# State space stage: carried products from split states and C, with the chunk order of one group rearranged

### What is the reference?

```python
def step(state, inp):
    xc, dtc, lac, bc, cc = inp
    cum = jnp.cumsum(lac, axis=1)
    decay = jnp.exp(jnp.where(causal, cum[:, :, None] - cum[:, None], -jnp.inf))
    xdt = xc * dtc[..., None]
    cb = jnp.einsum('blgn,bsgn->blsg', cc, bc)
    y = jnp.einsum('blsgr,bsgrp->blgrp', cb[..., None] * decay, xdt)
    y = y + jnp.einsum('blgn,bgrpn->blgrp', cc, state) * jnp.exp(cum)[..., None]
    tail = jnp.exp(cum[:, -1:] - cum)
    state = (state * jnp.exp(cum[:, -1])[..., None, None]
             + jnp.einsum('bsgn,bsgrp->bgrpn', bc, xdt * tail[..., None]))
    return state, y
```

### What does the change do?

The states `stt` (three 128x512 tiles) and C (one 128x512 tile) of each group get a high part, made on ACT as an fp32r copy, and a low part, made on DVE as the difference. The carried product becomes three fp32r passes over them. That is, for each group, four more ACT copies and four more DVE subtractions of 128x512, placed as the diff shows. On PE the carried products stand apart from the intra products: chunk 0, which was computed between `project(g + 1, 2)` and `project(g + 1, 3)`, now comes after `project(g + 1, 3)`, and the carried products of chunks 0 and 1 come before their intra products. Both transposes of the output of group g-1 stand ahead of the state increments, into two banks, and the wait for their eviction moves from chunk 2 to the first z half. On DVE the collection of chunk 0 comes after the last taps.

```diff
@@ -176,7 +176,8 @@
...
          "c_made": ("w0_hi", 1), "xg_made": ("cu_edge", 1), "t_made": ("rb_one", 1), "t_hi": ("toe_mm", 2), "t_lo": ("y_ready", 8),
          "f_hi": ("x_in0", 16), "f_lo0": ("x_in1", 16), "f_lo1": ("x_in2", 16),
-         "gv_hi": ("vec_ready", 3), "kd_lo": ("vec_turned", 4), "gv_late": ("norm_in", 16), "att_lo": ("w0_in", 16)}
+         "gv_hi": ("vec_ready", 3), "kd_lo": ("vec_turned", 4), "gv_late": ("norm_in", 16), "att_lo": ("w0_in", 16),
+         "st_hi": ("pt_ready", 48), "st_lo": ("ho_ready", 8), "c_hi": ("pv", 8), "c_lo": ("v_ready", 16)}
@@ -304,7 +305,8 @@
...
                               ("ybuf", [P, NT * 256], F32), ("szs", [P, NT * 256], F32), ("back", V, F32),
                               ("dt", [P, 256], F32), ("ecum", [P, 256], F32), ("ncum", [P, 256], F32),
-                              ("dsk", [P, 32], F32), ("hcol", [P, 8], F32)])
+                              ("dsk", [P, 32], F32), ("hcol", [P, 8], F32),
+                              ("stHi", [P, 3 * SEQ], F32R), ("stLo", [P, 3 * SEQ], F32R), ("cHi", V, F32R), ("cLo", V, F32R)])
                 m_ssd.update(m_conv2)
@@ -605,7 +607,7 @@
...
         def sy_bank(g, e):
-            return bank[{(LAST_G - 1, 1): 3, (LAST_G, 1): 6}.get((g, e), 7)]
+            return bank[6 if (g, e) == (LAST_G, 1) else (7, 3)[e]]
@@ -1476,6 +1478,17 @@
...
                     copy(tile(m_ssd2["sHi"], k), tile(m["sY"], k), S("sy_hi"))
+                def c_high(g):
+
+                    act.wait_ge(S("xc_ready"), 4 * g + 4)
+                    copy(m["cHi"][:, :], conv_tile(g, 3), L("c_hi"))
+
+                def state_highs(g):
+
+                    for step in range(3):
+                        act.wait_ge(S("state_ready"), 3 * g + step + 1)
+                        copy(tile(m["stHi"], step), tile(m["stt"], step), L("st_hi"))
+
                 def group(g):
@@ -1497,6 +1510,7 @@
...
                         return
                     exponential(NT * g)
+                    c_high(g)
                     biased(NT * g + 1)
@@ -1507,8 +1521,10 @@
...
                     biased(NT * g + 2)
                     if g:
+                        state_highs(g)
                         unit_high(UNIT_OF["z", g])
                     else:
+                        state_highs(0)
                         tap_mid(1, 1)
@@ -2291,6 +2309,17 @@
...
                         dve.wait_ge(S("state_ready"), 3 * g + step + 1)
+                def c_low(g):
+
+                    dve.wait_ge(*late("c_hi", g + 1))
+                    tt(m["cLo"][:, :], conv_tile(g, 3), m["cHi"][:, :].bitcast(F32), ALU.subtract).then_inc(L("c_lo"), 1)
+
+                def state_lows(g):
+
+                    for step in range(3):
+                        dve.wait_ge(*late("st_hi", 3 * g + step + 1))
+                        tt(tile(m["stLo"], step), tile(m["stt"], step), tile(m["stHi"], step).bitcast(F32), ALU.subtract).then_inc(L("st_lo"), 1)
+
                 def collect(g, c):
@@ -2342,9 +2371,11 @@
...
                     least(n)
                     low(U_SSD_OUT)
+                    c_low(g)
                     states(g)
                     least(n + 1)
                     keep_z(g)
+                    state_lows(g)
                     for c in (2, 3):
@@ -2372,6 +2403,8 @@
...
                     tap_rest(1, 1)
                     least(2)
+                    c_low(0)
+                    state_lows(0)
                     tap_rest(1, 2)
@@ -2390,10 +2423,12 @@
...
                     taps(g + 1, 1)
                     least(n + 2)
+                    c_low(g)
+                    state_lows(g)
                     taps(g + 1, 2)
-                    collect(g, 0)
                     least(n + 3)
                     taps(g + 1, 3)
+                    collect(g, 0)
                     end_of_group(g)
@@ -3181,6 +3216,8 @@
...
                         unit(UNIT_OF["z", g])
                     if g < LAST_G:
+                        if g and hf == 0:
+                            pe.wait_ge(S("sy_kept"), 2 * g)
                         pe.wait_ge(*((S("ex_ready"), NT * g + 4) if hf else (S("sz_ready"), NT * g) if g else (S("tap_done"), 6)))
@@ -3264,37 +3301,44 @@
...
                     if g < LAST_G:
                         pe.wait_ge(S("cb_ready"), 2 * (g + 1) + 2)
-                        if e and g < LAST_G - 1:
-                            pe.wait_ge(S("sy_kept"), 2 * g + 1)
-                        elif e:
+                        if e:
                             pe.wait_ge(S("sz_ready"), NT * g + 2)
...
                     ins.then_inc(S("sy_turned"), 1)
-                def chunk_out(g, c):
-
-                    n = NT * g + c
+                def carried_out(g, c):
+
                     if c == 0:
-                        pe.wait_ge(S("state_ready"), 3 * g + 3)
+                        pe.wait_ge(*late("c_lo", g + 1))
+                        pe.wait_ge(*late("st_lo", 3 * g + 3))
                     if c == 2:
                         pe.wait_ge(*((S("tap_done"), 4 * g + (7 if g else 8)) if g < LAST_G else (S("z_kept"), 2)))
                         pe.wait_ge(S("cb_ready"), 2 * g + 2)
-                        if g:
+                        if g == LAST_G:
                             pe.wait_ge(S("sy_kept"), 2 * g)
...
                         step = 2 - c if d else c - 1
                         if 0 <= step < 3:
-                            pe.matmul(carried_bank(c, d), conv_tile(g, 3)[:, P * c:P * (c + 1)], m["stt"][:, SEQ * step + 256 * d:SEQ * step + 256 * d + 256],
-                                      start=True, stop=True)
+                            of, at = slice(P * c, P * (c + 1)), slice(SEQ * step + 256 * d, SEQ * step + 256 * d + 256)
+                            product(carried_bank(c, d), m["cHi"][:, of], m["cLo"][:, of], m["stHi"][:, at], m["stLo"][:, at], True, True)
+
+                def intra_out(g, c):
+
+                    n = NT * g + c
                     pe.wait_ge(S("mt_ready"), n + 1)
...
                                         start=True, stop=True)
                     ins.then_inc(S("y_mm"), 1)
+
+                def chunk_out(g, c):
+
+                    carried_out(g, c)
+                    intra_out(g, c)
@@ -3304,14 +3348,16 @@
...
                         project(g + 1, 0)
                         turn_out(g - 1, 0)
+                        turn_out(g - 1, 1)
                     increments(g)
                     if g:
                         project(g + 1, 1)
-                        turn_out(g - 1, 1)
                     project(g + 1, 2)
-                    chunk_out(g, 0)
                     project(g + 1, 3)
-                    chunk_out(g, 1)
+                    carried_out(g, 0)
+                    carried_out(g, 1)
+                    intra_out(g, 0)
+                    intra_out(g, 1)
                     z_half(g, 0)
```

### What does the profiler show before the change?

One profiled execution on the slowest core, in us unless ns is written; L12 is line 12 of the kernel. 1 busy time (PEld: TensorE's weight loads), 2 busy tenths in 40 slices (PEclk: granted clock), 3 DMA queues, 4 the chain that ended last, 5 costly groups with the idle time before them and its releaser, 6 DMA issues.

```text
span 2001.1 us, 28229 instructions
## 1 busy us (share of the span) xinstructions
PE 1983.9 (99%) x10748; PEld 1684.8 (84%) x10748; DVE 1104.2 (55%) x1604; ACT 960.0 (48%) x1641; POOL 1205.0 (60%) x955
## 2 busy tenths in 40 slices
PE   9999999999999999999999999999999999999998
PEld 7888899988888888899888788988897888787787
DVE  3184677642256546577732388777886136653321
ACT  4124444622244446355522387677776235654543
POOL 4445888875533325989865558878886443424342
PEclk9999999999999999999999999999999999999999
DMA  5233332333432212323333434343433331112131
GB/s 173 85 105 97 105 96 95 106 87 102 117 106 85 86 63 85 105 86 106 99 90 99 119 106 130 106 127 106 112 108 94 89 112 64 64 64 85 43 105 64
DMA packets 259575, 193.69 MB, mean 97 GB/s; under 512 B 9555, under 2 KB 247431, under 8 KB 259448
## 3 DMA queue, kind: packets, MB, share of 16 engines
q1 hardware_dynamic: 256188, 190.67, 31.9%
q10 hardware_dynamic: 3260, 1.28, 0.3%
HBM read 189.66 MB, written 2.27 MB: 96 GB/s over the span
## 4 chain that ended last, share of the span: by engine, by line
PE 57%; issue 22%; POOL 15%; ACT 2%; DVE 2%; DMA 0%; POOLq 0%; ACTq 0%; SPq 0%; DVEq 0%
POOL wlo L834 14%; PE bank L2689 12%; PE bank L2690 12%; PE bank L2691 12%; PE bank L2916 5%; PE bank L2915 5%; PE bank L2917 5%; PE bank L3295 1%; PE bank L3291 1%; PE bank L3259 1%; POOL f0aLo L870 1%; DVE xc L2240 1%; POOL wlo L903 0%; DVE xC L2240 0%; PE bank L3273 0%
## 5 line engine op out<-in xcount | busy, mean ns | idle before, releaser
L834 POOL TENSOR_TENSOR wlo<-raw,whi 128x512 fp32r<-128x512 f32 (+1 forms) x532 | 677.7, 1305 | 680.8 <-ACT whi L992 667.9
L992 ACT ACTIVATE whi<-raw 128x2048 fp32r<-128x2048 f32 (+1 forms) x131 | 233.1, 1779 | 306.3 <-PE bank L2691 297.6
L2689 PE MATMUL bank<-hHi,whi 128*128 128x512 f32 (+1 forms) x880 | 349.2, 397 | 1.0 <-DVE hLo L2590 0.9
L2691 PE MATMUL bank<-hHi,wlo 128*128 128x512 f32 (+1 forms) x880 | 341.4, 388 | 0.0
L2690 PE MATMUL bank<-hLo,whi 128*128 128x512 f32 (+1 forms) x880 | 341.2, 388 | 0.0
L2689 PE MATMUL bank<-whi,hHi 128*128 128x256 f32 (+1 forms) x640 | 214.8, 336 | 0.4 <-issue 0.3
L2691 PE MATMUL bank<-whi,hLo 128*128 128x256 f32 (+1 forms) x640 | 208.4, 326 | 0.0
L2690 PE MATMUL bank<-wlo,hHi 128*128 128x256 f32 (+1 forms) x640 | 208.3, 325 | 0.0
L855 POOL TENSOR_TENSOR wlo<-raw,whi 128x512 fp32r<-128x512 f32 x134 | 196.7, 1494 | 18.5 <-ACT whi L1159 18.5
L2689 PEld LDWEIGHTS bank<-hHi,whi 128*128 128x128 f32 x880 | 165.3, 188 | 38.5 <-issue 2.3
L2691 PEld LDWEIGHTS bank<-hHi,wlo 128*128 128x128 f32 x880 | 165.2, 188 | 34.5
(11 more groups left out here) (510 smaller groups left out, 4500.6 us busy)
## 6 DMA issues: line engine op xcount, KB each, us to landing
raw<-in_ssd_w_in SPq DMA_DIRECT2D x48, 512.0 KB, 5.0
raw<-in_ffn_w_gate SPq DMA_DIRECT2D x44, 512.0 KB, 4.8
raw<-in_ffn_w_up SPq DMA_DIRECT2D x44, 512.0 KB, 4.8
raw<-in_gla_w_in SPq DMA_DIRECT2D x40, 512.0 KB, 4.6
rows<-cums SPq DMA_DIRECT2D x64, 256.0 KB, 5.4
raw<-in_ffn_w_down SPq DMA_DIRECT2D x32, 384.0 KB, 3.6
raw<-in_attn_w_qkv SPq DMA_DIRECT2D x24, 512.0 KB, 4.7
raw<-in_conv_w_in SPq DMA_DIRECT2D x23, 512.0 KB, 4.4
```

The source lines that it names most:

```text
L834: ins = pool.tensor_tensor(wlo[s][:, part], raw[s][:, part], whi[s][:, part].bitcast(F32), ALU.subtract)
L992: act.activation(whi[s][:, 0:w], raw[s][:, 0:w], ACT.Copy).then_inc(w_hi, 1)
L2689: pe.matmul(dst, hi1, hi2, start=first, stop=False)
L2691: return pe.matmul(dst, lo1, hi2, start=False, stop=last)
```

### How long did it take before?

| | before |
|---|---|
| median of three runs | 2003.9 us |
| the profiled execution's own time | 2002.81 us |
| its span in the profile | 2001.1 us |
| PE busy | 1983.9 us (99%) |
| DVE busy | 1104.2 us (55%) |
| ACT busy | 960.0 us (48%) |
| POOL busy | 1205.0 us (60%) |
| carried products (L3291), all groups | 96 records, from 1187.5 to 1511.7 us |
| granted PE clock | 0.999 of full speed |

### Faster or slower?

Run time went up by 1.5%.

The changed kernel takes 2032.75 us (median of four runs, 2030.53 to 2036.46); the kernel before takes 2003.52 us beside it. The ratio is 1.0148 with a 95% interval of 1.0136 to 1.016: slower by 29 us. The forecast was 2003.3 us, no change.

The account below looks back on a forecast made before the run. PE was taken to bound the stage; about 4 us gained, less about 2 for bank waits and 2 for the last group's stall, came near zero, perhaps 0.5 us gained: 2003.3 us, range 1999.9 to 2006.0.

Parts of the forecast that it names:

- ACT's copies: High parts made on ACT: no term in the sum; delaying the weights' high parts and exponentials was named only towards about 2006 us.
- the price of a subtraction: Added DVE work in a middle group: about 3 us, costing nothing.
- the 4.4 us that DVE idled: DVE idle time before the last chunk of a middle group, 4.4 us, said to absorb the added DVE work.
- a stall of 2 to 3 us: Last group: low parts done at 1504.2, PE at chunk 0 about 1501.3; output projection's fillers may hide some.
- A split product: Carried product on PE, 0.36 us in place of 0.43; 48 of them save 3.4 us.
- The wait for the taps: Middle groups: PE reaches the fourth projection before its bank is free, 0.3 to 0.4 us each, about 2 us together.
- The count of returns from fp32 to split passes: On PE, one slow first pass after fp32 work fewer in each group but the last, 0.6 us gained.
- strongest way to slower: Bank waits and last group's stall come in full, ACT's high parts delay weights' high parts and exponentials: about 2006 us.

### Why was the prediction wrong?

The main cause of the 29 us is the 32 DVE subtractions that make the low parts: with them alone left out, the kernel took 2008.33 us in place of 2032.75. They do it in two ways, the price of each in the middle groups and, in the first and last group above all, how late DVE comes to them. Of the other 5 us, the new order alone is 2.6 (2006.36 us against 2003.74), and what ACT's copies cost beyond the gain of the split products is 2.0 (2008.33 against 2006.36).

- **Where it failed: the price of a subtraction.** The forecast took about 0.75 us for each (about 3 us a group) and let them vanish in the 4.4 us that DVE idled. They took 1.7 us each, 6.8 us a group, because both operands come from SBUF while POOL also reads SBUF. With the first operand read from a PSUM bank instead, POOL as busy as before, they took 0.68 us (the kernel 2017.96 us); with both from SBUF and POOL held still, 0.68 us too (2022.06 us); in both cases a middle group fell from 47.4 to 45.4 us, which is 12 us over six groups. At 0.68 us the forecast's claim that they cost nothing in a middle group was right: with them left out altogether the group was no shorter.
- The sign was in the kernel before. DVE's product `szs<-szs,ybuf`, 128x512 and both from SBUF, took 0.69 us where POOL was idle and 1.68 us where POOL had just begun the low part of the z weights; another, `t<-dt,CB` in the last group, took 3.33 us for two. The 0.7 us of most DVE rows belong to operations with a bank as one operand. Rows of the kernel before, DVE, then POOL (idle from 1345.1 to 1350.6):

```profile
1339.74 1.68 DVE L2317 TENSOR_TENSOR szs<-szs,ybuf 128x512 f32<-128x512 f32 x1 [1.64 <-ACT szs L1449]
...
1349.01 0.69 DVE L2317 TENSOR_TENSOR szs<-szs,ybuf 128x512 f32<-128x512 f32 x1
```

```profile
1339.61 5.47 POOL L834 TENSOR_TENSOR wlo<-raw,whi 128x512 fp32r<-128x512 f32 x4
```

- The Trainium skill says in "SBUF — State Buffer", section "Who interferes with whom", that a DVE instruction with two SBUF inputs contends with a GpSimd instruction that reads SBUF, and one with at most one does not. The traces agree: 1.7, 0.68 and 0.68 us in the three arrangements. The page calls it an exclusive lock in which the other fully blocks. Here a subtraction every 1.69 us ran beside POOL pieces of 1.59 us on average, while alone they take 0.60 (2.41 for four) and 1.25 (5.02 for four), together 1.85; so by these rows they overlap a little, and the measurement decides.
- **Where it failed: group 0, which was not looked at.** The forecast counted waits in the middle groups and the last, and put group 0 at nothing. There PE was through with its projections at 1194.1 us, DVE came to the first low part only at 1197.7 and ended the last at 1203.4, so PE waited 9.5 us; then it ran at half clock until about 1213.4, which cost 4.5 us more by the same work at full clock. That stretch grew by 12.8 us. With the subtractions at 0.68 us, one operand from PSUM, it still grew by 9.2, and without them by 2.8. So their price is 3.7 of the 12.8 us, and 6.4 come from PE waiting for them at all, with the clock that follows. By the rows that is their place in DVE's order, behind taps that DVE worked on until 1197.1; no kernel with them elsewhere was run. The last 2.8 are ACT's: with its copies left out too and the products left in fp32, the stretch was as long as in the kernel before (34.6 us against 34.8).
- **The last group:** a stall of 2 to 3 us was forecast, 6.6 us were measured. The low part of C stood ahead of the states on DVE, and waited 2.0 us for its high part on ACT, behind four copies; it took 1.43 us and the three low parts 3.46. The forecast had DVE done with the low parts 4.6 us after the point where the states used to end; counted from the end of group 6 in both kernels, it was some 8 us (states at 1499.6, low parts at 1533.9). PE then ran part of the time at half clock, about 1.7 us more. Net, that stretch grew by 4.4 us, as 2.2 us of later waits that the kernel before has there are gone. The mechanism was the right one, its size was not, and the clock was no part of it.
- **The two parts are separate.** With fp32 carried products and no high or low parts in the first and last group alone, the kernel took 2019.07 us: these two groups gave back 12.6 and 3.9 us, and five of the six middle groups kept their 47.35 us.
- **What held.** A split product takes 0.36 us in place of 0.43, and six of them shortened a middle group by 0.38 us once the subtractions did not hold it (0.42 forecast). The wait for the taps that the moved chunk 0 brings, forecast at 0.3 to 0.4 us a group, is there: with the order changed alone and the products left in fp32 the kernel took 2006.36 us against 2003.74, and a middle group was 0.47 us longer. The count of returns from fp32 to split passes was short by one in a middle group, as the second transposes of the output moved too (about 0.09 us each), and the merged transposes and intra products cost 0.08 us each that the forecast had not.
- **ACT's copies** were put at nothing in the sum, and named only among the ways to slower. In group 0 the three copies of the states (1.66 us) stand ahead of a tap that DVE needs. With the copies and split products, but no subtractions, the kernel was 2.0 us slower than with neither, where the split products alone should have made it 3 us faster; so the copies, with the clock that falls behind a wait, cost about 5 us, an estimate from these two times.
- The "strongest way to slower", 2006 us, named the right kind of stall but took its prices from the same short rows, and had no term for the clock.

The measured pieces sum up: +1.0 ahead of the stage, +12.8, +12.3 and +4.4 make 30.5, against 30.4 us between the two spans.

### What carries over to other kernels?

Price a new DVE instruction by a row with the same kind of operands and the same neighbour: one that reads two SBUF tiles beside a busy POOL cost 1.7 us here and not the 0.69 of the rows around it. When work of 0.07 us per product is taken off a bound engine, and the operands for it are made on another, look for where the last of them is finished against where the first is read, in the first and the last group as well as in a steady one. A wait of several us on PE can be paid for twice, since the clock falls during it and comes back late: here 9.5 us of waiting brought 4.5 us of half clock.

### What did the runs show of the hardware beyond that?

- The contention goes both ways: POOL's four 128x512 pieces took 6.36 us beside DVE's subtractions and 5.02 us with DVE on banks.
- A short wait is sometimes enough for the clock to fall. The changed kernel's middle groups waited 1.7 us each, and in its profiled run the clock was 1.00 in every stretch of 45 us from 1230 to 1500; in the kernel with fp32 products in groups 0 and 7, one of six such waits, of the same 1.7 us, was followed by a clock of 0.50, and that group took 50.46 in place of 47.35 us. In the kernel without the subtractions a single wait of 1.8 us in group 0 was followed by 0.50 too, which cost 1.7 us. What tells these apart was not tried. It may be why the changed kernel's four runs spread over 6 us (2030.53 to 2036.46, with a mean clock of 0.995 in the shortest and 0.991 in the longest) and those of the kernel before over 1 us, but that is argued, not shown.
- Half clock did not double the time of a pass here: passes of 256 columns started 0.21 us apart at 0.50 and 0.12 at 1.00.
- A wait costs more than its row says, by the starts of the passes around it: 0.23 us in the record for the taps, 0.48 us between starts; 1.75 us for the last low part, 1.98 between starts, and a middle group was 1.97 us longer for it. The first pass after a wait is followed later than usual, by 0.09 to 0.11 us, as after fp32 work.
